# Ten modulation blocks of the second layer by GpSimd products and ScalarE row sums, in place of TensorE matmuls inside the first MLP

**Trace summary.** One profiled execution on the slowest core, in us unless ns is written; L12 is line 12 of the kernel. 1 busy time (PEld: TensorE's weight loads), 2 busy tenths in 40 slices (PEclk: granted clock), 3 DMA queues, 4 the chain that ended last, 5 costly groups with the idle time before them and its releaser, 6 DMA issues.

```text
span 1264.3 us, 21928 instructions; the slowest of 8 cores (1261.4 to 1264.3 us)
## 1 busy us (share of the span) xinstructions
PE 1189.7 (94%) x7423; PEld 635.9 (50%) x7555; DVE 749.7 (59%) x1275; ACT 530.1 (42%) x796; POOL 225.3 (18%) x304
## 2 busy tenths in 40 slices
PE   1788999999999999999999999998999999999996
PEld 0443677644444444444456665755444444444445
DVE  3475455467556765674774736464766556755647
ACT  1567999665121122113665554544751221122133
POOL 3121233041000000001423323234400000000021
PEclk9999999999999999999999999999999999999999
DMA  9931756506725445756023240507037313131104
GB/s 183 221 68 34 153 107 109 87 18 138 128 46 94 71 73 91 113 89 100 1 34 70 49 98 20 118 1 133 1 67 134 67 34 68 34 67 34 34 17 184
DMA packets 23611, 100.79 MB, mean 80 GB/s; under 512 B 3664, under 2 KB 9424, under 8 KB 13904
## 3 DMA queue, kind: packets, MB, share of 16 engines
q0 software_dynamic: 11840, 79.17, 36.8%
q1 hardware_dynamic: 11664, 20.21, 4.9%
HBM read 160.19 MB, written 11.53 MB: 136 GB/s over the span
## 4 chain that ended last, share of the span: by engine, by line
PE 81%; DMA 6%; DVE 5%; issue 4%; ACT 3%; POOL 0%; DVEq 0%; ACTq 0%; POOLq 0%; SPq 0%
PE ps L1006 26%; PE ps L1018 20%; PE ps L979 11%; PE ps L1032 6%; PE ps L942 4%; PE ps L919 3%; PE ps L1046 2%; DMA wsl<-wqkv 2%; DMA wsl<-w_mod 2%; DVE xT L1406 2%; PE ps L1058 2%; ACT arena L1151 2%; PE ps L880 1%; DVE arena L1398 1%; PE ps L1131 1%
## 5 line engine op out<-in xcount | busy, mean ns | idle before, releaser
L1151 ACT ACTIVATE arena<-ps 128x512 f32<-128x512 f32 (+1 forms) x328 | 247.8, 772 | 465.6 <-PE ps L1006 429.5
L1006 PE MATMUL ps<-hT,wsl 128*128 128x512 bf16 x1503 | 335.5, 379 | 1.5
L1406 DVE SCALAR_TENSOR_TENSOR xT<-ps,modT,xT 128x512 f32<-128x512 f32 (+1 forms) x392 | 284.0, 737 | 82.5 <-PE ps L979 52.1
L1018 PE MATMUL ps<-arena,wsl 128*128 128x512 bf16 x1123 | 254.4, 378 | 1.1
L1398 DVE TENSOR_TENSOR arena<-arena 128x512 bf16<-128x512 f32 x192 | 131.9, 692 | 194.4 <-ACT arena L1151 194.4
L1006 PEld LDWEIGHTS ps<-hT,wsl 128*128 128x128 bf16 x1536 | 148.4, 98 | 178.3
L1018 PEld LDWEIGHTS ps<-arena,wsl 128*128 128x128 bf16 x1152 | 106.6, 97 | 126.9
L979 PE MATMUL ps<-arena,wsl 128*128 128x512 bf16 (+1 forms) x628 | 127.3, 357 | 2.5 <-DVE wsl L1402 1.8
L1715 POOL DMA_DIRECT2D wsl<-w x32 | 17.2, 539 | 435.6 <-PE ps L1006 173.6
L979 PEld LDWEIGHTS ps<-arena,wsl 128*128 128x128 bf16 x640 | 62.4, 98 | 62.8 <-issue 3.2
L827 PE MATMUL ps<-scT,wsl 128*128 128x2 bf16 x640 | 88.4, 165 | 3.1 <-DVE maskt L1406 0.9
(11 more groups left out here) (137 smaller groups left out, 1192.0 us busy)
## 6 DMA issues: line engine op xcount, KB each, us to landing
wsl<-w POOLq DMA_DIRECT2D x32, 1024.0 KB, 10.0
wsl<-w_mod POOLq DMA_DIRECT2D x24, 1024.0 KB, 11.2
wsl<-wr POOLq DMA_DIRECT2D x8, 1024.0 KB, 10.8
xT<-xin POOLq DMA_DIRECT2D x2, 2048.0 KB, 31.6
yT<-xT SPq DMA_DIRECT2D x8, 512.0 KB, 2.6
wsl<-wqkv POOLq DMA_DIRECT2D x3, 1024.0 KB, 22.9
ns<-rsr SPq DMA_DIRECT2D x11, 256.0 KB, 4.4
xT<-xin SPq DMA_DIRECT2D x1, 2048.0 KB, 13.6
```

Of the source, the lines that this page charges most:

```text
L1006: ins = mm(ps[:, bk, :], w8(("w1", l, g))[:, kc, oc * 128:(oc + 1) * 128], hT[:, kc, tsl(t)], start=kc == 0, stop=kc == 7)
L1018: ins = mm(ps[:, bk, :], w4(("w2", l, g))[:, kc, oc * 128:(oc + 1) * 128], h1[:, G["units", l, g, t], kc, :], start=kc == 0, stop=kc == 3)
L1151: return nc.scalar.activation(out=out, in_=in_, func=func, **kw)
L1406: return nc.vector.scalar_tensor_tensor(out=out, in0=in0, scalar=scalar, in1=in1, op0=op0, op1=op1)
```

**Starting point.**

- time, median of 3 runs: 1267.49 us (1266.43 to 1477.71)
- profiled execution, its own time: 1265.33 us
- its span, slowest core: 1264.3 us
- TensorE matmul busy: 1189.7 us (94%)
- VectorE busy: 749.7 us (59%)
- ScalarE busy: 530.1 us (42%)
- GpSimd busy: 225.3 us (18%)
- weight loads, 1 MB each in SBUF: about 10 to 11 us from issue to landing

**Reference program.**

```python
def adaln_params(cond, w, b):
    m = (jax.nn.silu(cond) @ w + b)[:, None, :]
    return jnp.split(m, 6, axis=-1)
...
def sq_relu_mlp(h, w1, w2):
    return jnp.square(jax.nn.relu(h @ w1)) @ w2
...
for i in range(DEPTH):
    mc = adaln_params(c_ctx[None, :], w_mod[i], b_mod[i])
    ms = adaln_params(c, w_mod[i], b_mod[i])
    ...
    xp = xp + mc[5] * sq_relu_mlp(hp, mlp_w1[i], mlp_w2[i])
    xs = xs + ms[5] * sq_relu_mlp(hs, mlp_w1[i], mlp_w2[i])
```

**Patch.** The ten blocks `("mod", 1, 0)` to `("mod", 1, 9)` are stored transposed in HBM: output columns on the partitions, the 1024 inputs along the row. For each of a block's four groups of 128 columns and each of the two conditions, GpSimd multiplies 128 x 1024 weights by the broadcast SiLU of the condition (`scB`), and ScalarE sums each row into `modT` with an accumulating activation. That makes 80 products and 80 sums. The products rotate through three buffers. A block's slot is now free when GpSimd's last product has read it. The condition rows come by one DMA of 128 x 2048, and ScalarE computes their SiLU. The blocks are also spread in another way over the turns of the MLP: two each ahead of the first turn and in turns 1, 2 and 3, one each in turns 4 and 5.

```diff
+            elif BY_POOL(x[0]):
+                self.product(x)
...
+    def product(self, x):
+        self.sums.append(x)
+        self.add("modp", *x)
+        if len(self.sums) > 2 or x[1] == 7:
+            for y in self.sums[:1] if x[1] < 7 else self.sums[:]:
+                self.sums.remove(y)
+                self.add("moda", *y)
...
     def spread(self, b, gap=12):
         self.ensure(b)
         self.queued.add(b)
+        if BY_POOL(b):
+            for i in range(8):
+                self.fill.extend([(b, i)] + [None] * 7)
+            self.fill.append((b, "end"))
+            return
...
+def BY_POOL(b):
+    return b[1] == 1 and b[2] < 10
...
-    extras0 = [[("mod", 1, 0)], [("mod", 1, 1)]] + [[("mod", 1, hb) for hb in hbs] + [("rtab", i)] for i, hbs in enumerate(((2,), (3,), (4, 5), (6, 7), (8, 9)))] + [[("rload",)]]
+    extras0 = [[("mod", 1, 0)], [("mod", 1, 1)]] + [[("mod", 1, hb) for hb in hbs] + [("rtab", i)] for i, hbs in enumerate(((2, 3), (4, 5), (6, 7), (8,), (9,)))] + [[("rload",)]]
...
-        mixed[22:22] = [("mods", b) for b in ents[1]]
-        mixed[17:17] = [("mods", b) for b in ents[0]]
+        if l == 0:
+            mixed[26:26] = [("silus",)] + [("mods", b) for b in ents[0] + ents[1]]
+            mixed[14:14] = [("loadc",)]
...
+    prod = [f32(67584, 1024), f32(71680, 1024), f32(59648, 1024)]
...
-            return PMOD, b
+            return (MPP, (b, 7)) if BY_POOL(b) else (PMOD, b)
...
+            elif kind == "silus":
+                act.wait_ge(CB, 0)
+                ac(scB.rearrange("p n k -> p (n k)"), cB, AF.Silu).then_inc(SILB.of(0), 1)
+            elif kind == "moda":
+                b, i = a
+                u = order_of[b, i] % 3
+                act.wait_ge(MPP, (b, i))
+                c, n = i // 2, i % 2
+                ac(prod[u], prod[u], AF.Identity, accum_out=modT[:, b[1], 4 * b[2] + c, n:n + 1]).then_inc(MPA.of((b, i)), 1)
...
-                dve.wait_ge(PMOD, b)
+                if BY_POOL(b):
+                    pv = modT[:, l, c0:c0 + 4, :]
+                    dve.wait_ge(MPA, (b, 7))
+                else:
+                    dve.wait_ge(PMOD, b)
...
+            elif kind == "modp":
+                b, i = a
+                n_ = order_of[b, i]
+                c, n = i // 2, i % 2
+                pool.wait_ge(SILB, 0)
+                pool.wait_ge(SLOT[slot[b]], b)
+                if n_ >= 3:
+                    pool.wait_ge(MPA, by_order[n_ - 3])
+                tt(prod[n_ % 3], wsl[:, slot[b], c * 1024:(c + 1) * 1024], scB[:, n, :], ALU.mult).then_inc(MPP.of((b, i)), 1)
```

More of the change, by code:

```diff
@@ L86, in __init__ @@
         self.queued = set()
+        self.sums = []
         self.bank = Ring(range(8))
@@ L412, in mlp @@
                 mixed.append(rest.pop(0))
-        mixed[22:22] = [("mods", b) for b in ents[1]]
-        mixed[17:17] = [("mods", b) for b in ents[0]]
+        if l == 0:
+            mixed[26:26] = [("silus",)] + [("mods", b) for b in ents[0] + ents[1]]
+            mixed[14:14] = [("loadc",)]
+        else:
+            mixed[22:22] = [("mods", b) for b in ents[1]]
+            mixed[17:17] = [("mods", b) for b in ents[0]]
         for e in mixed:
@@ L423, in mlp @@
                 P.spread(e[1])
+            elif e[0] in ("loadc", "silus"):
+                add(*e)
             else:
@@ L563, in program @@
     d_sr = din("sr", [2, 4, 128, 512])
-    d_cst = din("cst", [128, 170])
+    d_cst = din("cst", [128, 170]); d_cb = din("cb", [128, 2048])
     d_wmod = din("w_mod", [2, 12, 128, 4096])
@@ L642, in program @@
     rcv = f32(49152, 1028)
+    scB = bf(45056, 2048).rearrange("p (n k) -> p n k", n=2)
+    cB = f32(67584, 2048)
+    prod = [f32(67584, 1024), f32(71680, 1024), f32(59648, 1024)]
     esc = [f32(49152 + 4352 + h * 1536, 384) for h in range(4)]
@@ L687, in program @@
     PMOD, MODD, GS = sig("mod_mm"), sig("mod_bias"), sig("mod_gain")
+    CB, SILB, MPP, MPA = sig("cond_in", 16), sig("silu_wide"), sig("mod_product"), sig("mod_summed")
     RTA, RTD = sig("rtab_act"), sig("rtab_dve")
@@ L793, in summed @@
         return norm != (0, 0) and not isinstance(part, tuple)
+    by_order = [st[1:] for st in steps if st[0] == "modp"]
+    order_of = {x: n for n, x in enumerate(by_order)}
     SQ = {}
@@ L1846, in sp_program @@
                     dma(out=rcv, in_=d_rconst[:, :]).then_inc(RCON.of(0), 16)
+            elif kind == "loadc":
+                sp.wait_ge(NKO[0], 0)
+                for t in range(3):
+                    sp.wait_ge(NST, (0, 1, t))
+                dma(out=cB, in_=d_cb[:, :]).then_inc(CB.of(0), 16)
             elif kind == "rload":
+                sp.wait_ge(MPA, by_order[len(by_order) - 1])
                 sp.wait_ge(NKO[0], 0)
@@ L1960 @@
     wrp = np.stack([wrp[:, :, 0][..., _DK], wrp[:, :, 1]], axis=2)
+    wm = f(f(w_mod).reshape(2, 8, 128, 12, 512).transpose(0, 3, 2, 1, 4).reshape(2, 12, 128, 4096))
+    wm[1, 0:10] = f(w_mod)[1, :, 0:5120].T.reshape(10, 4, 128, 1024).transpose(0, 2, 1, 3).reshape(10, 128, 4096)
     shared = {
-        "w_mod": f(f(w_mod).reshape(2, 8, 128, 12, 512).transpose(0, 3, 2, 1, 4).reshape(2, 12, 128, 4096)),
+        "w_mod": wm,
         "wqkv": f(f(attn_w_qkv)[0][:, _QKV].reshape(8, 128, 3, 512).transpose(2, 1, 0, 3).reshape(3, 128, 4096)),
@@ L1978 @@
         m = dict(shared)
+        m["cb"] = np.ascontiguousarray(np.broadcast_to(cc.reshape(1, 2048), (128, 2048)))
         xc = np.concatenate([x_sample[i], x_prompt[2 * i:2 * i + 2].reshape(512, D)], axis=0)
```

**Forecast.** The prediction took TensorE to bound the kernel in the first MLP: 8.3 us gained from small matmuls against 12 us of stalls behind late `w2` loads, about +4 us. It forecast 1271 us, range 1259 to 1289 us.

**After the run.** Run time went up by 3.6%.

The changed kernel takes 1312.71 us (median) against 1266.14 us of the kernel before, measured side by side. The ratio is 1.0363, with a 95% interval of 1.0350 to 1.0375: 46 us slower. Of the twelve executions behind the two medians, one of the kernel before and two of the changed one took 1448 to 1489 us, with the cores of one die at a lower clock; the ratio is that of the others. The profiled execution took 1310.82 us, its span is 1309.8 us.

What follows compares the result with a forecast made beforehand.

Steps and rivals of the forecast that it cites:

- The gain on TensorE, 8.3 us for 320 small matmuls: First MLP, TensorE: 32 small matmuls cost 0.83 us, so removing 320 gains 8.3 us, the whole gain there is.
- A product takes 2.2 us, and GpSimd keeps pace: First MLP, GpSimd: sixteen 2.2 us products and three load issues take about 37 us of a 41.4 us turn.
- the sum: First MLP: -8.3 us for small matmuls plus 12 us for stalls, about +4 us.
- waiting in order for late sums: Slower end, 1294 us with products at 2.73 us: VectorE and ScalarE waiting behind late sums would add to it.
- Two late `w2` loads in turns 1 and 2, about 6 us each, because a slot is free later: Slot free after 37 us, load lands at 47 us, TensorE wants it at 41.4 us: two stalls of about 6 us.
- The first turn just escapes a late load: First MLP, first turn: it starts four `w1` groups earlier, so it just escapes a stall.
- ScalarE's sums fit into its idle time: First MLP, ScalarE: its 80 sums fit into its idle time; no cost counted.

**Why the prediction was wrong.**

The prediction said 1271 us, at most 1289, from 8 us gained on TensorE and 12 us lost to two late weight loads. Measured were 1312.7 us. The main cause is that GpSimd's products hold VectorE: an operation with both inputs in SBUF waits for one product or for a whole run of them, PSUM is not emptied in that time, and TensorE stalls behind it. On the slowest core four of TensorE's seven stalls, 21.3 us of 43.3 us, end with VectorE alone. A late `w2` load stands behind the other three, 22.0 us. With products of 16 elements instead of 1,024, and all else kept, the kernel took 0.9989 of the time before, so the whole loss hangs on the length of GpSimd's operations. With fills that only write in their place, GpSimd equally busy, it took 1.0209: 20 us of the 46 us go with the reads, although the fills hold another kind of VectorE operation.

- *The gain on TensorE, 8.3 us for 320 small matmuls.* Right in the full turns. A turn took 41.44 us without small matmuls, against 42.25 us with 32 and 43.08 us with 64.
- *A product takes 2.2 us, and GpSimd keeps pace.* The size was right (2182 ns). But the pace was counted for GpSimd alone. **This is the step that failed:** the sum took a busy GpSimd as free for everybody else, and looked at VectorE only as waiting in order for late sums. VectorE's 92 squares rose from 692 to 1503 ns and its additions of 128 x 4 from 153 to 660 ns. With one input of the squares moved to PSUM they fell back to 689 ns beside the same products, and the kernel from 1.0363 to 1.0268 of the time before.
- *Two late `w2` loads in turns 1 and 2, about 6 us each, because a slot is free later.* Right as a mechanism, and in size where the squares are not held: 6.05 and 4.33 us with the fills. With the products the same two stalls were 9.26 and 10.21 us. Freeing the slot after the first product, with products that read no weights, brought nothing (1.0390), since GpSimd then ran eight products in a row and VectorE was held longer, 15.9 us once. Only with a gap after each product as well did the kernel come down to 1.0128. The waits stood side by side, and taking away one made room for the other.
- *The first turn just escapes a late load.* Wrong: TensorE waited 2.4 to 3.8 us for its load in all six edits (slowest core of each), with products of 16 elements too, so the length of the products is not what made it late. In the kernel before, that load went out at 320.29 us, when a small matmul had freed a slot; in the changed one at 325.52 us, when a `w1` matmul had. Why it goes out later was not followed further.
- *ScalarE's sums fit into its idle time.* Right: all 80 were there with products of 16 elements, and the kernel took 0.9989.
- *The clock was not in the sum.* After stalls the granted clock was lower (0.87 over 40 us, between its levels of 1.2 and 2.4 GHz), and the same 96 matmuls took 23.7 us instead of 20.9 us: about 11 us in all, a quarter of the loss. TensorE had idled before each of these slow groups.

The Trainium skill, page "SBUF — State Buffer", section "Who interferes with whom", says that a VectorE instruction with two SBUF inputs contends with a GpSimd instruction that reads SBUF, and not with one that only writes it. The trace agrees on both halves: 1503 ns beside products, 692 ns beside fills.

What stays open is the split among the rest that the kernel with the fills still loses, 26 us: late loads (13.5 us), held `TENSOR_SCALAR` operations (9.1 us) and matmuls at the lower clock (about 11 us), less the small matmuls' 8 us, were read from one core's trace and not taken away one at a time. How much of the 22.0 us behind late loads comes from the hold is open too: the loads' stalls were 13.5 us with the fills and 14.6 us with the squares reading PSUM.

**What to carry to other kernels.**

Before work goes to an idle GpSimd, list what VectorE does in the same stretch: operations with both inputs in SBUF (here a 128 x 4 addition, for 10.3 us), and `TENSOR_SCALAR` (6.1 us beside fills), can be held for a whole run of GpSimd operations, and in-order VectorE passes that on to whoever waits for its PSUM banks. Here one input in PSUM made the squares immune (689 ns). A wait named as the last one may hide another just behind it; test them together before you call one harmless.

**What the runs showed of the hardware that was not expected.**

- VectorE often did not get its turn between two GpSimd products that followed each other without a gap. An addition of 128 x 4 was held through five products (10.3 us), a `TENSOR_SCALAR` of 128 x 8 through eight (15.9 us). Elsewhere it did: four squares alternated with four products (9.88 and 9.71 us). What decides between the two is open. The same page of the Trainium skill, section "SBUF: two separate sides", says that the lock is held for the whole instruction. By that alone VectorE would come in after one product; the trace shows waits through a whole run as well, and the trace decides. With a wait of GpSimd for its own previous product the additions fell from 660 to 247 ns.
- `TENSOR_SCALAR` with one input in SBUF was held by fills that read nothing, 6126 ns instead of 413 ns, while squares and additions with two SBUF inputs were not (692 and 156 ns).
- The residual, `SCALAR_TENSOR_TENSOR` with one input in PSUM and one in SBUF, was held by nothing: 746 ns beside the products, 749 ns before.
